# Second expert matrices issued by GpSimd into a queue of their own, in a hybrid attention and mixture-of-experts layer

### Which function is being tuned?

```python
h = x
u = rms_norm(h, norm_mix_g);  proj = u @ w_in                 # 1024 x 3592
h = h + concat(retention(...), forgetting_attention(...)) @ w_out
z = rms_norm(h, norm_ffn_g)
top_val, top_idx = top_k(z @ w_router + b_router, 4);  gates = softmax(top_val)
for e in range(32):                                           # tokens that picked e
    a = clamped_swiglu(z[tok] @ w_exp_in[e] + b_exp_in[e])    # w_exp_in[e]: 1024 x 2048, 8.4 MB
    y = a @ w_exp_out[e] + b_exp_out[e]                       # w_exp_out[e]: 1024 x 1024, 4.2 MB
    out[tok] += y * gate
return rms_norm(h + out, norm_final_g)
```

### Which lines change?

SyncE keeps the first matrices, the second matrix of expert 0 (with semaphores of its own, `w2_first_in`) and the last second matrix. The second matrices of experts 1 to 30 are issued by GpSimd in a loop. SyncE's two loops and the `CAUGHT_UP` order become one loop of first matrices, each of which waits only for its slot; the last second matrix follows the last first matrix once F(30) is over. Bytes, buffers, the shapes of the transfers and TensorE's order of work stay.

```diff
--- before.py
+++ after.py
@@ -315,6 +315,7 @@
         w1_in = [[sem(f"w1_in{s}{j}") for j in range(W1_LOADS)] for s in range(2)]
         w1_third_in = [sem(f"w1_third_in{q}") for q in range(4)]
         w1_last_in = [sem(f"w1_last_in{q}") for q in range(4)]
+        w2_first_in = [sem(f"w2_first_in{j}") for j in range(W2_LOADS)]
         w2_in = [sem(f"w2_in{j}") for j in range(W2_LOADS)]
         w2_last_in = [sem(f"w2_last_in{q}") for q in range(4)]
         wout_half_used, w1_used, w2_used = sem("wout_half_used"), sem("w1_used"), sem("w2_used")
@@ -435,10 +436,10 @@
                              w_exp_out[0, EXPERTS - 1, rows, :].rearrange("(p b) n -> p b n", b=W2_ROWS)[:, 2 * half:2 * half + 2, :]) \
                     .then_inc(w2_last_in[q], 16)
 
-            def load_w2(e, j):
+            def load_first_w2(j):
                 rows = slice(j * W2_ROWS * P, (j + 1) * W2_ROWS * P)
                 sp.dma_start(w2[:, j * W2_ROWS:(j + 1) * W2_ROWS, :],
-                             w_exp_out[0, e, rows, :].rearrange("(p b) n -> p b n", b=W2_ROWS)).then_inc(w2_in[j], 16)
+                             w_exp_out[0, 0, rows, :].rearrange("(p b) n -> p b n", b=W2_ROWS)).then_inc(w2_first_in[j], 16)
 
             def reload_w1(i, x, slot):
 
@@ -446,13 +447,6 @@
                 load_w1(x, slot, 0)
                 sp.wait_ge(h_ready[1], i - 1)
                 load_w1(x, slot, 1)
-
-            def reload_w2(i, e):
-
-                sp.wait_ge(w2_used, i)
-                load_w2(e, 0)
-                sp.wait_ge(y_done, i)
-                load_w2(e, 1)
 
             def one_round(r):
                 i0 = r * EXPERTS
@@ -468,47 +462,32 @@
                     sp.wait_ge(rows_ready, 2)
                     load_w1(1, 1, 1)
                     sp.wait_ge(wout_half_used, 1)
-                    load_w2(0, 0)
+                    load_first_w2(0)
                     sp.wait_ge(psum_full, full("out3"))
-                    load_w2(0, 1)
+                    load_first_w2(1)
                 else:
                     sp.wait_ge(y_done, i0)
                     for x in range(2):
                         for j in range(W1_LOADS):
                             load_w1(x, x, j)
                     for j in range(W2_LOADS):
-                        load_w2(0, j)
+                        load_first_w2(j)
                 for q in range(4):
                     if q < 3:
                         sp.wait_ge(w1_used, 3 * i0 + q + 1)
                     else:
                         sp.wait_ge(h_ready[1], i0 + 1)
                     load_w1_quarter(2, 0, q, w1_third_in)
-                reload_w1(i0 + 3, 3, 1)
-                with sp.Fori(0, (CAUGHT_UP - 1) // 2) as pair:
-                    e = 2 * pair + 1
-                    reload_w2(i0 + e, e)
-                    reload_w1(i0 + e + 3, e + 3, 0)
-                    reload_w2(i0 + e + 1, e + 1)
-                    reload_w1(i0 + e + 4, e + 4, 1)
-                reload_w2(i0 + CAUGHT_UP, CAUGHT_UP)
-                with sp.Fori(0, (EXPERTS - 4 - CAUGHT_UP - 1) // 2) as pair:
-                    e = 2 * pair + CAUGHT_UP + 1
-                    reload_w2(i0 + e, e)
-                    reload_w1(i0 + e + 2, e + 2, 0)
-                    reload_w2(i0 + e + 1, e + 1)
-                    reload_w1(i0 + e + 3, e + 3, 1)
-                for e in (EXPERTS - 4, EXPERTS - 3):
-                    reload_w2(i0 + e, e)
-                    if e == EXPERTS - 4:
-                        reload_w1(i0 + e + 2, e + 2, 0)
+                with sp.Fori(0, EXPERTS // 2 - 2) as pair:
+                    e = 2 * pair + 3
+                    reload_w1(i0 + e, e, 1)
+                    reload_w1(i0 + e + 1, e + 1, 0)
                 for q in range(4):
                     if q < 3:
                         sp.wait_ge(w1_used, 3 * (i0 + EXPERTS - 3) + q + 1)
                     else:
                         sp.wait_ge(h_ready[1], i0 + EXPERTS - 2)
                     load_w1_quarter(EXPERTS - 1, 1, q, w1_last_in)
-                reload_w2(i0 + EXPERTS - 2, EXPERTS - 2)
                 sp.wait_ge(h_ready[1], i0 + EXPERTS - 1)
                 for q in range(4):
                     load_last_w2(q)
@@ -563,6 +542,21 @@
                 .then_inc(split_done, 1)
             pool.wait_ge(u_ready, TT)
             pool.dma_start(gain, norm_final_g.rearrange("(a d) -> a d", a=1).to_broadcast([P, DM])).then_inc(gains_in, 16)
+
+            def load_w2(e, j):
+                rows = slice(j * W2_ROWS * P, (j + 1) * W2_ROWS * P)
+                pool.dma_start(w2[:, j * W2_ROWS:(j + 1) * W2_ROWS, :],
+                               w_exp_out[0, e, rows, :].rearrange("(p b) n -> p b n", b=W2_ROWS)).then_inc(w2_in[j], 16)
+
+            def one_round(r):
+                i0 = r * EXPERTS
+                with pool.Fori(1, EXPERTS - 1) as e:
+                    pool.wait_ge(w2_used, i0 + e)
+                    load_w2(e, 0)
+                    pool.wait_ge(y_done, i0 + e)
+                    load_w2(e, 1)
+
+            rounds(pool, one_round)
 
 
         @block.tensor
@@ -903,7 +897,7 @@
             def one_round(r):
                 i0 = r * EXPERTS
                 whole = r * (EXPERTS // 2 - 1)
-                seconds = r * (EXPERTS - 1)
+                seconds = r * (EXPERTS - 2)
                 pe.wait_ge(sel_ready, i0 + 1)
                 gather()
                 pe.wait_ge(routed, 1)
@@ -913,24 +907,24 @@
                 first_layer(i0, 0, w1_in[0], whole + 1)
                 first_layer(i0 + 1, 1, w1_in[1], whole + 1, turned=i0)
                 output_bias(i0)
-                second_layer(i0, w2, w2_in, seconds + 1)
+                second_layer(i0, w2, w2_first_in, r + 1)
                 first_layer(i0 + 2, 0, w1_third_in, r + 1, added=i0, turned=i0 + 1)
                 output_bias(i0 + 1)
-                second_layer(i0 + 1, w2, w2_in, seconds + 2)
+                second_layer(i0 + 1, w2, w2_in, seconds + 1)
                 with pe.Fori(0, EXPERTS // 2 - 2) as pair:
                     e = 2 * pair + 2
                     i = i0 + e
                     first_layer(i + 1, 1, w1_in[1], whole + pair + 2, added=i - 1, turned=i)
                     output_bias(i)
-                    second_layer(i, w2, w2_in, seconds + e + 1)
+                    second_layer(i, w2, w2_in, seconds + e)
                     first_layer(i + 2, 0, w1_in[0], whole + pair + 2, added=i, turned=i + 1)
                     output_bias(i + 1)
-                    second_layer(i + 1, w2, w2_in, seconds + e + 2)
+                    second_layer(i + 1, w2, w2_in, seconds + e + 1)
 
                 i = i0 + EXPERTS - 1
                 first_layer(i, 1, w1_last_in, r + 1, added=i - 2, turned=i - 1, following=False)
                 output_bias(i - 1)
-                second_layer(i - 1, w2, w2_in, seconds + EXPERTS - 1)
+                second_layer(i - 1, w2, w2_in, seconds + EXPERTS - 2)
                 turn_act(i)
                 pe.wait_ge(y_ready, i)
                 pe.wait_ge(cab_ready, i)
```

### What did one profiled run look like?

The page is one execution under the profiler, slowest core; times in us unless marked ns, Lnnn a source line. Parts: engine busy times, 40 slices in busy tenths (PEclk is TensorE's granted clock), DMA queues, the critical chain, the costliest instruction groups (busy, mean ns, idle before and its releaser), DMA issues.

```text
span 1089.5 us, 14083 instructions
## 1 busy us (share of the span) xinstructions
PE 1019.2 (94%) x5860; PEld 399.0 (37%) x5860; DVE 279.1 (26%) x565; ACT 134.7 (12%) x261; POOL 15.2 (1%) x27
## 2 busy tenths in 40 slices
PE   8999998999999999999999999999999999999995
PEld 4445544433333333333333333333333333333331
DVE  2264333122212222222222211222222122222123
ACT  2134122000000000000000000000000000000001
POOL 0120000000000000000000000000000000000000
PEclk9999999999999999999999999999999999999998
DMA  9941796999999999999999999999999999999993
GB/s 342 371 122 58 286 423 269 395 435 431 429 431 432 428 431 434 398 411 428 428 431 432 429 433 428 428 430 431 429 431 434 436 427 429 434 427 429 428 423 150
DMA packets 32181, 427.74 MB, mean 393 GB/s; under 512 B 5024, under 2 KB 5472, under 8 KB 14912
## 3 DMA queue, kind: packets, MB, share of 16 engines
q1 hardware_dynamic: 31232, 425.12, 92.4%
q0 software_dynamic: 768, 2.25, 0.8%
q10 hardware_dynamic: 160, 0.07, 0.0%
HBM read 426.36 MB, written 1.05 MB: 392 GB/s over the span
## 4 chain that ended last, share of the span: by engine, by line
PE 54%; DMA 43%; DVE 1%; SPq 1%; issue 1%; ACT 0%; DVEq 0%
DMA ring<-in_w_exp_in 28%; PE psum L834 19%; DMA ring<-in_w_exp_out 14%; PE psum L897 13%; PE psum L590 9%; PE psum L812 3%; PE psum L821 3%; PE psum L721 3%; PE psum L868 1%; PE psum L575 1%; PE psum L850 0%; PE psum L876 0%; PE psum L884 0%; DMA g_rows<-in_norm_ffn_g 0%; SPq L421 0%
## 5 line engine op out<-in xcount | busy, mean ns | idle before, releaser
L834 PE MATMUL psum<-ring,state 128*64 128x512 f32 x2048 | 479.0, 600 | 35.7 <-DMA ring<-in_w_exp_in 34.0
L834 PEld LDWEIGHTS psum<-ring,state 128*64 128x64 f32 x2048 | 136.8, 136 | 303.7 <-issue 259.7
L897 PE MATMUL psum<-ring,state 128*64 128x512 f32 x1024 | 226.9, 593 | 12.6 <-DMA ring<-in_w_exp_out 12.6
L1425 DVE TENSOR_TENSOR acc<-acc,psum 128x1024 f32<-128x1024 f32 x64 | 78.1, 1221 | 486.4 <-PE psum L821 486.4
L964 ACT ACTIVATE state<-psum 128x512 f32<-128x512 f32 (+1 forms) x136 | 70.9, 545 | 836.6 <-PE psum L868 557.1
L897 PEld LDWEIGHTS psum<-ring,state 128*64 128x64 f32 x1024 | 72.2, 137 | 156.7 <-issue 131.8
L590 PE MATMUL psum<-ring 128*128 128x512 f32 x224 | 98.1, 596 | 0.0
L1430 DVE TENSOR_SCALAR state<-psum 128x512 f32<-128x512 f32 x32 | 22.1, 692 | 209.7 <-PE psum L834 209.7
L821 PE MATMUL psum<-state 64*128 64x512 f32 x256 | 72.0, 640 | 0.7 <-ACT state L964 0.7
L812 PEld LDWEIGHTS psum<-sel,state 128*128 128x128 bf16 x1536 | 53.7, 118 | 27.2 <-issue 27.2
L590 PEld LDWEIGHTS psum<-ring 128*128 128x128 f32 x224 | 42.5, 192 | 51.2 <-issue 51.1
(11 more groups left out here) (178 smaller groups left out, 301.1 us busy)
## 6 DMA issues: line engine op xcount, KB each, us to landing
ring<-in_w_exp_in SPq DMA_DIRECT2D x60, 4096.0 KB, 29.6
ring<-in_w_exp_out SPq DMA_DIRECT2D x62, 2048.0 KB, 19.6
ring<-in_w_exp_in SPq DMA_DIRECT2D x8, 2048.0 KB, 18.3
ring<-in_w_in SPq DMA_DIRECT2D x6, 2048.0 KB, 15.0
ring<-in_w_out SPq DMA_DIRECT2D x2, 2048.0 KB, 11.7
ring<-in_w_exp_out SPq DMA_DIRECT2D x4, 1024.0 KB, 26.2
ring<-in_w_in SPq DMA_DIRECT2D x4, 512.0 KB, 7.3
acc<-in_x SPq DMA_DIRECT2D x2, 512.0 KB, 4.2
```

The lines of the kernel that those rows point to most:

```text
L834: ins = mm(psum[half * 64:half * 64 + 64, H0 + n, :], xT[:, k, :], w1[slot][:, k, cols], start=(k == 0), stop=(k == KC - 1))
L897: ins = mm(psum[half * 64:half * 64 + 64, Y, :], lhs, weights[:, k, half * NW:(half + 1) * NW], start=False, stop=(k == KC - 1))
L1425: v.tensor_tensor(acc[:, t, :], acc[:, t, :], psum[:, at:at + 2, :].rearrange("p b n -> p (b n)"), ALU.add).then_inc(comb_added, 1)
```

### How fast was the old version?

| | before |
|---|---|
| median of 3 runs | 1093.04 us (1091.02 to 1094.35) |
| profiled execution, its own time | 1091.29 us |
| span of the profiled execution | 1089.5 us |
| PE / weight loads / DVE / ACT / POOL busy | 94% / 37% / 26% / 12% / 1% |
| bytes moved | 427.74 MB, mean 393 GB/s |
| queue q1 (SyncE, hardware) | 425.12 MB |
| queue q0 (GpSimd, software) | 2.25 MB |
| granted clock, mean | 0.997 |
| chain that ended last | PE 54%, DMA 43% |

### Faster or slower?

Slower: a run takes 2.7% more time than it did.

The changed kernel takes 1121.45 us (1119.56 to 1128.63, 4 runs) against 1093.69 us (1091.02 to 1094.37) for the kernel before: ratio 1.0267, interval 1.024 to 1.0293, so 27.8 us slower. The profiled execution took 1119.95 us and has a span of 1118.2 us; that of the kernel before took 1091.29 us, 2.4 us under its median, so a difference between two profiled executions can be some us larger than that between the medians.

A forecast was written before the change was run, and what follows sets the result against it. DMA was taken to bind at 430 GB/s; +5.5 us for loading ahead of need, -3.2 us for the holes and a little for GpSimd's queue gave 1096 us, range 1088 to 1109 (faster 0.22, within 0.3% 0.30, slower 0.48).

The forecast's parts named there:

- DMA binds where the change acts, and no byte is saved: From about 200 us to the weights' end, 16 DMA engines bind at 430 GB/s; the change moves not a byte less.
- The two holes near 450 us go, worth 3.2 us: Two slow slices where SyncE's stream changes its order, 398 and 411 GB/s, lose 2.0 and 1.2 us; this goes.
- The steady rate stays: From about 200 us to the end of the weights, steady speed should stay at 430 GB/s.
- The queues share about equally: Assumed near the end: at equal shares only 3 to 3.5 MB of w1(31) can be open without stalling F.
- the sum: Whole kernel: +5.5 us for loading ahead of need, less 3.2 us for the holes, about +2.5 us.
- Loading ahead of need costs its bytes, at the end: By the middle of S(29), 2.3 MB or so are loaded ahead of need; TensorE's closing work starts 5 to 6 us later.
- A little more for handling in GpSimd's software queue: Handling in GpSimd's software queue adds a little to the sum of about +2.5 us, making 1096 us.
- The best case: the engines favour the first matrices, only the holes go, 1089.5 us: Strongest way to end faster: delivery stays close to the order of need, only the holes go, 1089.5 us.
- A worse case: GpSimd's queue is slow, every second layer waits while first matrices run into full buffers, 10 us or more: GpSimd's queue is served so slowly that every S waits while w1 fills its buffers, costing 10 us or more.

### Why was the prediction wrong?

**The main cause of the measured outcome.** A first matrix holds an expert's first-layer weights (8.4 MB, two buffer slots), a second matrix its second-layer weights (4.2 MB, one slot). A third is too little for one slot: by estimate, from its release to the use of its last half pass some 26 us (475.7 to 501.6 us in the changed kernel), in which a third of 428 GB/s moves 3.7 MB of the 4.2. Cutting the first matrices' packets to 16 KB, with everything else of the change kept, brought the time from 1121.5 to 1099.0 us; cutting the second matrices' packets to 8 KB raised it to 1166.2 us. Issuing the second matrices by ScalarE in a hardware queue left it at 1123.2 us, so neither GpSimd nor its software queue is to blame. Of the 27.8 us between the medians, the profiled executions show 28.3 by the middle of the second layer of expert 29. They split into 15 us for 6.5 MB loaded ahead of need and 13 us for a rate of 422 instead of 428 GB/s.

The Trainium skill, "DMA: Bandwidth & Descriptors", section "Queues, rings and completion order", says that each DMA engine takes the queues it has work for in turn, a packet at a time. The traces agree: 965 packets against 964 with 28.05 MB against 14.19 in 100 us with ScalarE's queue. A turn was mostly one row where the trace can tell: an engine that was the last at work on a second matrix (498 to 504 us of the changed kernel) started its 16 KB packets, 0.61 us each, 1.82 us apart, which leaves room for one 32 KB packet of 1.21 us; only its last two followed each other directly.

**What adds to it.** The engines do not end a transfer together. In that stretch TensorE stood for 5 us to wait for the last one, and the other 15 had been done for 2.5 us when it stopped; in 5 of the 13 waits at most two engines were still to finish when TensorE stopped. With rows of equal length the engines ended closer together (0.7 us between the first and the last in the median, 2.5 in the changed kernel). No run changes the share and leaves the straggling, so how much of the loss each makes is not shown. The share does harm without it: with the second matrices' rows cut to 8 KB, at least 10 of the 16 engines still had to finish in each of the 14 waits, and the kernel was the slowest of all.

**Step by step.**

- *DMA binds where the change acts, and no byte is saved.* Right. Over the long stretches no kernel moved more than the 428 to 429 GB/s of one queue. The Trainium skill, "DMA: Bandwidth & Descriptors", section "Rules for kernel authors", says that spreading transfers over several issuing engines gives no bandwidth; this case's 422 GB/s against 428 agrees.
- *The two holes near 450 us go, worth 3.2 us.* The holes did go: the slices there rose from 398 and 411 to 424 and 430 GB/s. The gain was drowned.
- *The steady rate stays.* Wrong for this kernel: 422 GB/s, worth 13 us. Summed over the trace's packets from 200 us to the middle of the second layer of expert 29, the engines were idle some 7 us longer and the packets took some 6 us more than the same bytes did before (a 32 KB packet 1234 ns on average, before 1218). The idle part has a visible course: a wait of 5 us, both first slots are full some 10 us after it, then the second matrix gets most of the engines (72.2% against 22.2%) and lands early, and then both queues are empty until TensorE frees a buffer (DMA share 0.75 for 4 us). With equal shares the rate was 428 GB/s.
- *The queues share about equally.* This is the step that failed. It was assumed and not read from the lengths of the rows. The measured share is 2 to 1. At equal shares the first layers starve, as they did with the first matrices' rows cut to 16 KB (41.8 us of waits, none of them in a second layer); at 2 to 1 the second layers starve and the first matrices fill their slots. With this step put right the sum nearly holds: with rows of 16 KB in both queues the kernel took 2.6 us more than with the same rows in one queue, where the prediction's sum gives 2.3 to 2.5 us. That is no proof of it: the 2.6 us are hardly clear of the noise, and 14 waits of up to 4.9 us and a clock of 0.975 stand in it that the sum had not.
- *Loading ahead of need costs its bytes, at the end.* Right in kind, mis-sized: 2.3 MB and 5 to 6 us were predicted. The changed kernel had 6.2 MB less to move than before in the middle of the second layer of expert 29 (7.7 MB against 13.9), and had moved 6.5 MB more since 200 us, 15 us at 428 GB/s. With equal shares the difference was 3.2 MB, 7.5 us. The kernel before with its one queue, but issuing in the order in which buffers come free to the end, showed the same cost with no second queue in play: 5.5 MB, 13 us in the profiled execution, and a median of 1102.5 us, 9.2 us over before.
- *A little more for handling in GpSimd's software queue.* Not there: with ScalarE's hardware queue in its place the kernel took 1123.2 us against 1121.5.
- *The best case: the engines favour the first matrices, only the holes go, 1089.5 us.* Its condition came true and its outcome did not. The engines did favour the first matrices, 2 to 1, and the kernel was 27.8 us slower. The prediction took the second matrices for the ones that can wait; they have one slot, so they cannot. (By its own terms, 1093.0 - 3.2, the figure would be 1089.8 us.)
- *A worse case: GpSimd's queue is slow, every second layer waits while first matrices run into full buffers, 10 us or more.* Its picture came true in part, in 13 of the second layers, and for another reason; the range ended at 1109 us and left no room for its size.

**What the prediction had not seen: long waits.** In one queue that issues in the order in which buffers come free, the lack of second matrices came as 52 waits of at most 1.3 us, 56.6 us in all; with two queues as 13 of 4.5 us on average, 58.0 us in all. After the 11 longest of them, 3.4 us and more, the granted clock fell to 1.2 GHz for some microseconds and the next half layer took 5.0 to 6.6 us; after the other two, of 1.5 and 1.0 us, it took 3.65 us, as at full clock. TensorE's busy time grew by 17 us (1036.0 against 1019.2). That does not by itself set the time: with equal shares it grew by 13 us (1032.6) at a clock of 0.975, and the kernel was only 5.7 us slower than before, 3 us of them the price of the shorter rows. How much of the lost rate would vanish if the clock stayed up was not measured; it stays open.

### What carries over to other kernels?

Where DMA bound, one queue in the order of need was worth more here than two queues that each wait only for their own buffer (by 27.8 us with unequal rows, by 2.6 us with equal ones against one queue with the same rows): what is loaded ahead of need is taken from what is needed next, and the bytes are paid for at the end. Before a stream is split over two queues, compute each one's share from the length of its contiguous rows, not from the number of queues, and compare it with the share of bytes that it must deliver and with how early it must deliver them. Even a share that fits the bytes (here a third for a third) was too little for the stream with one buffer, which may start only at its release.

### What did the runs show of the hardware that was not expected?

- Bytes follow the packets, whatever kind of queue: 32 against 16 KB gave 66.2% and 33.3% of the engines' time, 16 against 16 KB 49.8% and 50.3%, and 32 against 8 KB 82.6% and 18.8%.
- Rows of 16 KB instead of 32 KB for the first matrices, some two thirds of the bytes, cost one queue 3 us in 1093 (ratio 1.0028).
- An idle time of 5.0 us in front of the second half of a layer was followed by a granted clock of 0.56 over the next 6.8 us; with 52 waits of at most 1.3 us the mean clock was 0.993, and the halves of second layers after them took 3.65 us each, as at full clock.
- Where two busy queues shared an engine, it took mostly one row of each in turn: a last engine's 16 KB packets of 0.61 us came 1.82 us apart, beside 32 KB packets of 1.21 us.
- The engines can end a transfer far apart: 15 of 16 by 499.1 us and the last at 506.2 us, for 2.1 MB. The waiting layer pays for the last one.
